# Moving a small modulation matmul group to another bank and another place in TensorE's order

## The diff under test

The late chunks go to columns 384 to 511 of bank 7. Chunk 0 is issued after the transposes of the normalized output instead of right after the product with the values, and no longer waits for the copy of the third projection tile. The wait for the copy to `late_rows` of the iteration before now stands ahead of the product with the values. On ScalarE that copy goes ahead of the third tile's copy. The matmuls and their number stay.

```diff
-        ADA_BANK = 2
...
-                ada(ada_late[n], [ps[32 * b:32 * b + 32, ADA_BANK, 384:512] for b in (2 * n, 2 * n + 1)], late_used)
+                ada(ada_late[n], [ps[32 * b:32 * b + 32, 7, 384:512] for b in (2 * n, 2 * n + 1)], late_used)
...
                     pe.wait_ge(a_on, l)
+                    if not (isinstance(h, int) and h == 3):
+                        pe.wait_ge(late_out, l)
...
                     last.then_inc(a_pv, 1)
-                    pe.wait_ge(a_staged, min(3 * h, 24) if isinstance(h, int) else 3 * h)
-                    if not (isinstance(h, int) and h == 3):
-                        pe.wait_ge(late_out, l)
-                    ada_chunk(h, 0)
...
                         last = nc.tensor.transpose(ps[:, 4, t * P:(t + 1) * P], o_n[:, t, :], ident)
                     last.then_inc(a_oT, 1)
+                    ada_chunk(h, 0)
...
-                if P_on:
-                    stage_out(2, 2)
                 if o_on:
                     act.wait_ge(late_used, 2 * h - 4)
-                    A(late_rows[:, bass.ds((h - 3) * P, P)], ps[:, ADA_BANK, 384:512], ACT.Copy).then_inc(late_out, 1)
+                    A(late_rows[:, bass.ds((h - 3) * P, P)], ps[:, 7, 384:512], ACT.Copy).then_inc(late_out, 1)
+                if P_on:
+                    stage_out(2)
```

More of the change, by code:

```diff
@@ L1079, in a_iteration, with stage_out @@
                           MIX_COLS if isinstance(h, int) and h >= 7 else UNIT)
-                def stage_out(t, n):
-                    act.wait_ge(a_proj, 3 * h + n + 1)
-                    if n == 0:
+                def stage_out(t):
+                    act.wait_ge(a_proj, 3 * h + t + 1)
+                    if t == 0:
                         if store_value is not None:
@@ L1090, in a_iteration @@
                 if P_on:
-                    stage_out(0, 0)
+                    stage_out(0)
                 if o_on:
@@ L1103, in a_iteration @@
                 if P_on:
-                    stage_out(1, 1)
+                    stage_out(1)
                 if o_on:
```

## The computation

```python
mod = jax.nn.silu(c) @ w_ada + b_ada
sh1, sc1, g1, sh2, sc2, g2 = [m[:, None, :] for m in jnp.split(mod, 6, axis=-1)]
h = _rmsnorm(x, norm1_g) * (1.0 + sc1) + sh1
proj = h @ w_in
...
# per head of attention A
s = jnp.einsum('bqhd,bkhd->bhqk', qf[:, j * qb:(j + 1) * qb], kf[:, :kend])
p = jax.nn.softmax(jnp.where(mask, s, NEG_INF), axis=-1)
p = p.reshape(bsz, A_HEADS, 2, qb, kend)
a = p[:, :, 0] - lam * p[:, :, 1]
outs.append(jnp.einsum('bhqk,bkhd->bqhd', a, vf[:, :kend]))
...
return _rmsnorm(o, subln_g) * (1.0 - lam_init)
```

## Where the time went without the edit

| what | value |
|---|---|
| time of the profiled execution | 868.07 us |
| span of the profiled execution | 866.3 us |
| TensorE busy | 726.2 us (84%) |
| VectorE busy | 345.4 us (40%) |
| ScalarE busy | 269.1 us (31%) |
| TensorE busy from 161 to 184 us (about one iteration of attention A) | 22.13 of 23.00 us |
| TensorE busy from 230 to 247 us (the drain) | 12.74 of 17.00 us, granted clock 0.90 |
| matmuls of the late chunks (L548, `ada_late`) | 101.4 to 245.8 us |

### Its profile

How to read it: one execution, slowest core, us unless ns; L and a number is a source line. 1 busy time by engine, 2 the same in 40 slices (tenths; PEclk the granted TensorE clock), 3 DMA queues, 4 the chain that set the end, 5 groups by cost and what they waited for, 6 DMA issues and landing times.

```text
span 866.3 us, 13623 instructions
## 1 busy us (share of the span) xinstructions
PE 726.2 (84%) x5265; PEld 603.7 (70%) x5265; DVE 345.4 (40%) x540; ACT 269.1 (31%) x483; POOL 101.9 (12%) x159
## 2 busy tenths in 40 slices
PE   0689999999799799999988999745998788788770
PEld 0388988888689799899987999734655555555440
DVE  0475555555632434333441546641233113113123
ACT  1345444444344344344543452300111001001000
POOL 2003211111100001111010000010010101101014
PEclk9789999999999999999989999857999989989885
DMA  9956266656364568442314534399899999999705
GB/s 320 316 147 200 76 192 182 186 164 217 113 194 146 146 176 246 115 128 74 102 50 130 163 111 146 118 424 417 333 420 417 417 418 418 418 416 418 328 16 179
DMA packets 131176, 199.17 MB, mean 230 GB/s; under 512 B 11688, under 2 KB 113464, under 8 KB 117816
## 3 DMA queue, kind: packets, MB, share of 16 engines
q1 hardware_dynamic: 123032, 185.63, 60.6%
q0 software_dynamic: 6208, 11.02, 3.6%
q10 hardware_dynamic: 1888, 1.86, 0.7%
HBM read 193.47 MB, written 16.55 MB: 242 GB/s over the span
## 4 chain that ended last, share of the span: by engine, by line
PE 52%; issue 23%; ACT 9%; DVE 8%; DVEq 3%; POOL 2%; POOLq 2%; ACTq 1%; DMA 0%
PE ps L548 29%; PE ps L543 6%; PE ps L544 6%; PE ps L545 6%; ACT w_hi L1053 3%; DVE w_lo L1349 2%; ACT probs L1124 1%; PE ps L930 1%; PE ps L934 1%; PE ps L966 1%; DVE amap L1393 1%; DVE ss L1401 1%; ACT probs L1100 1%; DVEq L1418 1%; PE ps L698 1%
## 5 line engine op out<-in xcount | busy, mean ns | idle before, releaser
L548 PE MATMUL ps<-e_w,xgT 128*64 128x256 f32 x1024 | 129.6, 417 | 32.4 <-issue 31.2
L548 PEld LDWEIGHTS ps<-e_w,xgT 128*64 128x64 f32 x1024 | 91.3, 151 | 66.6 <-issue 39.9
L1349 DVE TENSOR_TENSOR w_lo<-raw,w_hi 128x2048 fp32r<-128x2048 f32 (+1 forms) x36 | 100.6, 2793 | 85.1 <-ACT w_hi L1053 85.1
L543 PE MATMUL ps<-hT_hi,w_hi 128*128 128x320 f32 x320 | 102.7, 321 | 5.8 <-DVE w_lo L1349 5.6
L544 PE MATMUL ps<-hT_lo,w_hi 128*128 128x320 f32 x320 | 99.9, 312 | 0.0
L545 PE MATMUL ps<-hT_hi,w_lo 128*128 128x320 f32 x320 | 99.9, 312 | 0.0
L1053 ACT ACTIVATE w_hi<-raw 128x2048 fp32r<-128x2048 f32 (+1 forms) x36 | 83.1, 2309 | 27.9 <-PE ps L545 27.9
L543 PE MATMUL ps<-w_hi,hT_hi 128*128 128x384 f32 x192 | 67.5, 351 | 5.2 <-DVE hT_lo L1370 5.2
L1654 DVE TENSOR_SCALAR h_s<-h_e 128x256 f32<-128x256 f32 x16 | 4.7, 295 | 162.6 <-ACT h_e L1255 162.6
L543 PEld LDWEIGHTS ps<-hT_hi,w_hi 128*128 128x128 f32 x320 | 61.2, 191 | 8.3 <-DVE w_lo L1349 5.5
L544 PE MATMUL ps<-w_lo,hT_hi 128*128 128x384 f32 x192 | 65.3, 340 | 0.0
(11 more groups left out here) (251 smaller groups left out, 1216.6 us busy)
## 6 DMA issues: line engine op xcount, KB each, us to landing
e_w<-in_w SPq DMA_DIRECT2D x96, 1024.0 KB, 22.1
raw<-in_w_in SPq DMA_DIRECT2D x45, 512.0 KB
ada_late<-in_w_ada SPq DMA_DIRECT2D x16, 1024.0 KB, 5.1
ada_first<-in_w_ada SPq DMA_DIRECT2D x8, 1024.0 KB, 21.5
raw<-in_w_in SPq DMA_DIRECT2D x8, 1024.0 KB
raw<-in_w_oa SPq DMA_DIRECT2D x4, 1024.0 KB
raw<-in_w_ob SPq DMA_DIRECT2D x4, 1024.0 KB
raw<-in_w_out SPq DMA_DIRECT2D x4, 1024.0 KB
```

The source lines that it names most:

```text
L543: nc.tensor.matmul(out, lhs_hi, rhs_hi, start=first, stop=False, skip_group_check=True)
L548: return nc.tensor.matmul(out, lhs, rhs, start=first, stop=last, skip_group_check=True)
L1349: V.tensor_tensor(w_lo[j][:, :, 0:width], raw[j][:, :, 0:width], f32(w_hi[j][:, :, 0:width]), ALU.subtract).then_inc(split_done, 1)
```

## On the chip

Slower: a run takes 1.0% more time than it did.

The changed kernel takes 876.31 us (median of four runs, 874.27 to 880.69) against 867.85 us for the kernel before in the same comparison. The ratio is 1.0102, with a 95% interval of 1.0069 to 1.0136: slower by 8.5 us. The profiled execution took 878.22 us, with a span of 876.5 us. It lies 1.9 us above the median, so the losses read from its trace add up to a little more than 8.5 us.

A forecast was written before the change was run, and what follows sets the result against it. Attention A was taken as bound by nearly always busy TensorE and a slightly longer chain through VectorE and ScalarE to o_n and oT_lo. Losses of 3.75 + 1.4 + 4.8 = 10.0 us gave 878.0 us, between 873.5 and 882.5.

The forecast's parts named there:

- TensorE would arrive early and wait for o_n in every full iteration: Attention A, full iterations: TensorE reaches the output's transposes 1.94 us sooner and idles about 1.6 us for o_n.
- The wait for oT_lo would vanish: Attention A, full iterations: TensorE reaches the last four transposes about 0.75 us after oT_lo; 3.75 us over five iterations.
- Iteration 8 would lose 1.4 us: Attention A's drain: iteration 8 loses the chunk's 1.94 us less its idle time of 0.53 us, 1.4 us.
- Iterations 9 and 10 would lose 2.4 us each: Attention A's drain: the chunk filled waits for o_n and now follows them; 1.94 us each, put at 2.4 for lower clock.
- The way to the other side: Attention A: earlier o_n and scores' maximum let the chunk fill only existing waits; 4.9 us less, 863.2 us; faster: chance 0.05.
- Bank and waits: Attention A: the chunks' new bank and changed waits; the prediction gave them no term in its sum.

## Afterwards

### Why the prediction was right

The forecast was 878.0 us, slower by about 10 us, in a range of 873.5 to 882.5. Measured were 876.31 us, 8.5 us slower. The main cause is the chunk's place in TensorE's order. It used to run in time in which TensorE would otherwise wait, in the full iterations for the normalized output o_n; now it runs behind o_n's transposes, where the rest of the iteration waits for it. With the order alone changed, and bank, waits and ScalarE's order left as before, the kernel took 876.95 us, against 866.53 us for the kernel before in that comparison.

- **TensorE would arrive early and wait for o_n in every full iteration.** Right. About 1.6 us of idle time was forecast, and 1.2 to 1.35 us were measured. The trace counts it from the modelled end of the last matmul, 0.33 us after its start; in the flow of matmuls that start every 0.17 us the gap is about 1.5 us (177.28 - 175.60 - 0.17).
- **The wait for oT_lo would vanish, and TensorE would come about 0.75 us too late for it, 3.75 us in five iterations.** Right. oT_lo is the low part of the transposed output. From the end of o_n to the last four transposes of q and k it took 4.08 us before and 4.86 us after, and the five iterations grew from 112.40 to 116.32 us, 3.92 us. With 1.94 us of unused matmuls added where the chunk had been, they grew by only another 0.36 us each: the rest of that time is idle in the changed kernel.
- **Iteration 8 would lose 1.4 us.** The place of the loss was right but a second cause was missing. From the map transposes of iteration 7 to those of iteration 8 it took 18.20 us before (224.72 - 206.52), 19.39 us with the order alone changed, which is a loss of 1.19 us, and 20.92 us in the changed kernel's trace, a loss of 2.72 us. The other 1.53 us are the clock. The chunk had also filled the wait for the probabilities ahead of the scores. Without it TensorE idles 2.02 us there, and in the changed kernel's trace the granted clock was then 0.50 from about 216.4 to 219.8 us.
- **Iterations 9 and 10 would lose 2.4 us each, because the chunk had filled time in which TensorE waits for o_n.** Direction right, size too high for the changed kernel's trace: 1.17 us and 1.76 us. The reason holds for iteration 10, where the wait for o_n grew from 0.49 to 2.37 us. In iteration 9 that wait stayed (2.63 and 2.64 us); there the chunk had filled the wait for the probabilities, which is 1.78 us now. The 2.4 us had come from one chunk that took 3.46 us instead of 1.94 at the lower clock. But that slow stretch was already there before (granted clock 0.51 from 234.3 to 237.7 us), the changed kernel has one like it (0.50 from 240.3 to 243.5 us) and ends its two chunks after it, and in iteration 10 its clock stayed at 1.00. Why the two chunks of iteration 9 took only 1.07 us more than the one chunk before (4.53 and 3.46 us) stays open. In the four traces with the move in the drain, this pair of iterations lost between 2.9 and 5.3 us, the most where the clock was low longest.
- **The way to the other side, a chunk that only fills the waits of 0.87 and 0.53 us and makes the kernel 4.9 us faster.** It did not come about. It needed o_n and the scores' maximum to come earlier. The scores did come 1.9 us earlier after the map transposes in a full iteration, but VectorE takes their maximum only behind o_n, and o_n came 13.78 us after those transposes where it had come 13.80 us after them. What it hangs on is a chain of ScalarE and VectorE steps that TensorE does not feed in that stretch, one of them 2.77 us long (ScalarE's splitting of the next weights). Whether o_n comes earlier with that step behind it was not tried.
- **Bank and waits.** The forecast gave them no part. With the changed kernel's bank, waits and ScalarE order but the chunk ahead of the product with the values, the full iterations took 112.37 us, as before. That kernel's median of 871.88 us is some 3.5 us more than attention A explains; the cause of that remainder stays open.

The sum of the terms was 10.0 us; attention A grew by 9.57 us in the trace. That they lie so close is in part luck: the full iterations were right to 0.2 us, but iteration 8 was put 1.3 us too low and iterations 9 and 10 together 1.9 us too high, and the two nearly cancel.

### What to carry to other kernels

Independent work on a busy engine belongs where that engine would wait, ahead of the late operand and not behind it. Before moving such a block, look at when the next operand is ready on the other engines: here o_n was complete only 0.4 us ahead of its transposes, so a block of 1.94 us taken from ahead of them could not bring them forward by more than that. An idle time that can be seen in one place (0.87 us at oT_lo) is not a free slot if another operand, in this case o_n, becomes the limit as soon as the work is moved towards it. In this pipeline's drain the same move cost more per iteration (5.65 us in three, against 3.92 us in five), since there is less other work and the new idle time was in some traces followed by the lower clock.

### What the runs showed of the hardware that was not expected

The same idle time was not always followed by a lower TensorE clock. Granted clock of TensorE (the column after the busy time) in stretches of 2 us behind the idle time of 2.02 us in iteration 8, changed kernel:

```profile
215.50:217.50 2.00, 2.00 (x11) 0.72 0.03 7
217.50:219.50 2.00, 2.00 (x9) 0.50 0.00 0
219.50:221.50 2.00, 2.00 (x14) 0.93 0.00 0
```

and with the order alone changed, behind the same 2.02 us:

```profile
216.80:218.80 2.00, 2.00 (x14) 1.00 0.01 2
218.80:220.80 2.00, 2.00 (x16) 1.00 0.00 0
```

With the move in the drain only, the clock was 0.50 right after it:

```profile
212.80:214.80 2.00, 2.00 (x7) 0.50 0.04 12
214.80:216.80 2.00, 2.00 (x12) 0.70 0.00 0
```

A granted clock of 0.50 is the 1.2 GHz level and 1.00 the 2.4 GHz level. From the scores of iteration 8 to the transposes of o_n it took 9.41 us (224.64 - 215.23) in the first, 7.88 us in the second and 9.45 us in the third. With unused matmuls in the chunk's old place, which leave 0.15 us of idle time there, it took 7.88 us, as in the kernel before (219.63 - 211.75). The three fences come from single executions of three kernels, in which TensorE has the same instructions in that stretch.

The changed kernel's times also spread more: twelve executions lie between 873.08 and 880.69 us, and those of the kernel before between 864.90 and 868.90 us. That the clock makes this spread was not shown. The Trainium skill's "TensorE: Matmul & The Clock Gate", section "Part 1: The HAM clock gate (the "warmup" mystery)", says of the rise to the higher level in a run of matmuls that its moment varies from run to run. Here it is the fall that differs, from trace to trace: after the same 2.02 us the granted clock was at 0.50 at once in one, from about 1.2 us after the scores began in another, and not in the 8 us from 216.8 us on in the third. That it differs so between runs of one kernel is not shown here.
